# Where three lent buffers stand in the order of a weight stream's buffers

**Trace summary.** The page is one execution under the profiler, slowest core; times in us unless marked ns, Lnnn a source line. Parts: engine busy times, 40 slices in busy tenths (PEclk is TensorE's granted clock), DMA queues, the critical chain, the costliest instruction groups (busy, mean ns, idle before and its releaser), DMA issues.

```text
span 657.7 us, 6412 instructions; the slowest of 8 cores (603.6 to 657.7 us)
## 1 busy us (share of the span) xinstructions
PE 594.4 (90%) x2810; PEld 276.4 (42%) x2810; DVE 116.1 (18%) x220; ACT 89.8 (14%) x154; POOL 6.0 (1%) x16
## 2 busy tenths in 40 slices
PE   8999999999998999999998999998677787777875
PEld 6778345588433334475532333332222222222322
DVE  4482955301303001121100100000000000000001
ACT  2115652101306111100001000000000000000000
POOL 0000000000000000000000000000000000000000
PEclk9999999998999999999999799999999999999989
DMA  8999995978799999999999999999999999999993
GB/s 314 422 420 365 421 420 229 421 328 320 272 416 419 422 421 422 421 420 421 407 415 430 426 427 425 429 427 428 429 427 428 427 425 427 427 428 427 430 423 141
DMA packets 28155, 262.32 MB, mean 399 GB/s; under 512 B 3160, under 2 KB 3168, under 8 KB 5088
## 3 DMA queue, kind: packets, MB, share of 16 engines
q1 hardware_dynamic: 27072, 257.19, 93.8%
q0 software_dynamic: 1056, 4.73, 1.8%
HBM read 261.37 MB, written 0.53 MB: 398 GB/s over the span
## 4 chain that ended last, share of the span: by engine, by line
PE 67%; DMA 28%; ACT 2%; another core or an unknown queue 1%; DVE 0%; issue 0%; POOLq 0%; DVEq 0%; POOL 0%
PE ps L551 28%; DMA ring<-in_doubles 15%; PE ps L560 11%; DMA h_all<-in_doubles 8%; DMA gla_area<-in_doubles 6%; PE ps L594 4%; PE ps L663 4%; PE ps L714 2%; PE ps L850 2%; PE ps L716 2%; PE ps L833 2%; PE ps L649 2%; PE ps L573 1%; PE ps L656 1%; PE ps L784 1%
## 5 line engine op out<-in xcount | busy, mean ns | idle before, releaser
L560 PE MATMUL ps<-ring,gla_area 128*64 128x512 f32 x440 | 99.1, 596 | 13.3 <-DMA ring<-in_doubles 9.7
L551 PE MATMUL ps<-ring,h 128*64 128x512 f32 x400 | 92.8, 607 | 13.3 <-DMA ring<-in_doubles 13.3
L551 PE MATMUL ps<-ring,gla_area 128*64 128x512 f32 x272 | 63.6, 611 | 5.8 <-DMA ring<-in_doubles 5.1
L560 PEld LDWEIGHTS ps<-ring,gla_area 128*64 128x64 f32 x440 | 30.8, 137 | 75.2 <-issue 53.7
L551 PEld LDWEIGHTS ps<-ring,h 128*64 128x64 f32 x400 | 28.8, 139 | 71.7 <-issue 61.2
L1450 DVE TENSOR_SCALAR stage<-ps,stat 128x512 f32<-128x512 f32 x8 | 6.0, 750 | 241.0 <-PE ps L551 241.0
L1138 ACT ACTIVATE gla_area<-ps 128x512 f32<-128x512 f32 x8 | 4.8, 597 | 252.7 <-PE ps L573 252.7
L551 PEld LDWEIGHTS ps<-ring,gla_area 128*64 128x64 f32 x272 | 19.6, 139 | 41.9 <-issue 38.4
L551 PE MATMUL ps<-gla_area,h 128*64 128x512 f32 x128 | 29.1, 596 | 4.9 <-DMA gla_area<-in_doubles 4.9
L551 PE MATMUL ps<-ring,h_all 128*64 128x512 f32 x128 | 28.1, 595 | 0.0
L663 PE MATMUL ps<-ring,h_all 128*128 128x512 f32 x64 | 27.8, 592 | 0.0
(11 more groups left out here) (244 smaller groups left out, 521.7 us busy)
## 6 DMA issues: line engine op xcount, KB each, us to landing
ring<-in_doubles SPq DMA_DIRECT2D x40, 2048.0 KB, 47.5
ring<-in_w_in SPq DMA_DIRECT2D x31, 1024.0 KB, 14.5
gla_area<-in_doubles SPq DMA_DIRECT2D x12, 2048.0 KB, 46.3
ring<-in_xv SPq DMA_DIRECT2D x13, 1024.0 KB, 19.8
ring<-in_w_out SPq DMA_DIRECT2D x12, 1024.0 KB, 15.0
ring<-in_xq SPq DMA_DIRECT2D x12, 1024.0 KB, 11.1
ring<-in_xk SPq DMA_DIRECT2D x12, 1024.0 KB, 17.8
h_all<-in_doubles SPq DMA_DIRECT2D x6, 2048.0 KB, 43.8
```

Source lines behind the costliest of these rows:

```text
L551: mm = pe.matmul(ps[c * TOK:(c + 1) * TOK, bank, :], rows(kk), slot(s)[:, HALF * kk + c, :], start=start and kk == 0, stop=stop and kk == ...
L560: mm = pe.matmul(ps[c * TOK:(c + 1) * TOK, Y_BANK[k] + b, :], rows, slot(s)[:, HALF * b + c, :], start=start, stop=stop, tile_position=(0, ...
```

**Timings so far.**

| what | us |
| --- | --- |
| time, median of 3 runs (660.16 to 660.33) | 660.24 |
| the profiled execution's own time | 659.92 |
| its span, slowest core | 657.7 |
| PE busy | 594.4 (90%) |
| DMA, bytes moved and mean rate | 262.32 MB, 399 GB/s |
| chain that ended last: PE, DMA | 67%, 28% |
| TensorE for four slots of w_out (chain of waits, from 170.55) | 7.02 |
| TensorE for w_out slots 37 and 38 (from 178.62) | 3.58 |
| memory's load, issue to landing | 17.1 |

**Task.**

```python
h = rmsnorm(x, norm_mix_pre)
aq, ak, av, bq, bk, bv, bg, zf, zb, cx, cy = split(h @ w_in)
oa = windowed_gqa(aq, ak, av, rel_bias, attn_sink)
ob = gla_mixer(bq, bk, bv, bg, zf, zb, ...)
oc = rglru_mixer(cx, cy, conv_w, conv_b, ...)          # the recurrence
x = x + rmsnorm(concat(oa, ob, oc) @ w_out, norm_mix_post)
h = rmsnorm(x, norm_x_pre); memn = rmsnorm(mem, norm_mem)
x = x + rmsnorm(cross_attention(h, memn, xq, xk, xv, xo), norm_x_post)
h = rmsnorm(x, norm_ff_pre)
x = x + rmsnorm(square(relu(h @ w_up)) @ w_down, norm_ff_post)
```

**Change tried.** In the list of spans, LRU_KEPT is free after 24 used slots where it was 22, and the two LRU_LENT buffers after 23 where it was 20; they leave the stream at w_out's slot 39 instead of 36. By `place_slots`:

- before, slots 33 and 34 are in the lent buffers and 38 in the kept one; after, slots 37 and 38 are in the lent ones and 40 in the kept one
- after, slots 33 to 36 are in buffers that fall free with 21, 21, 22 and 23 used slots and don't wait for the recurrence; slot 37 is the first that does
- slots 41 to 53 wait for the same numbers of used slots as before
- slots 54 to 57 (xq) wait for 34, 35, 36 and 37 used slots, where they waited for 36, 37, 38 and 39; from slot 58 on the numbers are the same, apart from slots near the first pair
- LAST_LENT_SLOT is 38 where it was 34, so the memory's load waits for 39 used slots where it waited for 35

```diff
-SPANS = [(FIRST_BUFFER, 0, 1)] + [(b, 0, len(SLOTS)) for b in range(RING)] + [(GATES_BUFFER, S_CB + 5, len(SLOTS)), (LRU_KEPT, S_CB + 6, len(SLOTS))]
-SPANS += [(b, S_CB + 4, FIRST["w_out"] + 4) for b in LRU_LENT] + [(H_LENT[1], S_AK + 4, FIRST["xq"] + 10)]
+SPANS = [(FIRST_BUFFER, 0, 1)] + [(b, 0, len(SLOTS)) for b in range(RING)] + [(GATES_BUFFER, S_CB + 5, len(SLOTS)), (LRU_KEPT, S_CB + 8, len(SLOTS))]
+SPANS += [(b, S_CB + 7, FIRST["w_out"] + 7) for b in LRU_LENT] + [(H_LENT[1], S_AK + 4, FIRST["xq"] + 10)]
```

**Effect.** New time over old: 0.9982, so close to no change.

| kernel | us, median | runs |
| --- | --- | --- |
| before, beside the change | 659.83 | 20 |
| after | 658.78 | 20 |

The ratio is 0.9982, with a 95% interval of 0.9975 to 0.9989: the change takes 1.2 us (0.7 to 1.6) off the kernel. The median before, measured beside it, is 0.4 us under the 660.24 from which the prediction started. The comparison leaves out runs in which a die fell into a lower clock.

The account below looks back on a forecast made before the run. The prediction took the DMA byte stream to bound the end. Closing the hole at 95 to 110 us would bring nothing, that at 175 to 180 us 1.2 to 1.6 us: 660.2 - 1.4 = 658.8 us, range 657.6 to 660.4.

Parts of the forecast that it names:

- the end is set by the byte stream: From 180 us on, DMA engines never idle; total bytes plus earlier DMA idle time fix the end.
- the four w_out transfers ahead of the recurrence: At 95 to 110 us, four 1 MB transfers close 6.6 us of DMA idling; nothing expected at the end.
- the head start of the four xq transfers: Slots 54 to 57 go out about 3.5 us sooner, filling the DMA idling at 175 to 180 us.
- the hole at 175 us: DMA idling at 175 to 180 us: 1.15 us by busy time, 1.6 us by bytes; forecast to be filled.
- behind it nothing runs dry: After 175 to 180 us the DMA stream never idles, so 1.2 to 1.6 us reach the end.
- The memory: Load issued at 182.2 us, landing near 200, before a transpose at 201.6; slower case lands near 206, kernel 662 us.

**Why the time came out where it was forecast, and the reason did not.**

The time was forecast at 658.8 us and measured at 658.78; the forecast was a gain of 1.4 us and the measured one is 1.2. That the two agree is luck: the gain that was forecast was lost on the way, and another of nearly the same size, which was not in the forecast, took its place.

**The main cause.** The main cause is that the first transfer of w_up goes out 1.74 us sooner. The kept buffer (number 14) now takes its first slot at 24 used slots, behind buffers 8 and 9, where it took it at 22, ahead of them. The order in which these three take slots is handed on each time round the ring. Before, slots 92, 93 and 94 lay in buffers 14, 8 and 9; now they lie in 8, 9 and 14. From slot 112 on the weights come in pairs that need two neighbouring buffers, and the first pair takes 8 and 9: it can go out when 94 slots are used and not 95. That is one slot of TensorE, 1.74 us (325.65 us against 327.39, in two cores whose TensorE kept the same time), at a place where the stream has only the 4 MB issued from 317 us on outstanding. At 317 us TensorE frees a buffer again after a long stretch without one, and the queue's issue there serves as a mark for each core. Of the 1.74 us, 1.2 reach the end: from that mark to the store of the result it is 333.6 us with the pair at 94 (mean of three profiled runs) and 334.8 at 95 (three as well). With the kept buffer's place alone changed, the kernel took 658.52 us against 659.86 (0.9983), the whole gain. With everything changed but this pair held at 95, it took 659.49 us against 659.63 (ratio 1.0001) in its second timing and 658.93 against 659.86 (0.9989, 0.9978 to 1.0000) in its first. Held at 97 it took 662.57 us (1.0050): against 95, 3.4 us later at the issue and 3.3 us later at the end.

**That the end is set by the byte stream: right.** From 450 to 640 us the DMA engines move 427 GB/s while TensorE is busy 144.58 of the 190 us, and holding one transfer back by 3.4 us moved the end by 3.3. In the last 20 us TensorE's clock plays a part too, as said under what stays open. The Trainium skill, Perfetto Trace Analysis, section "Optimization Strategy", says that a kernel can have several regimes in which the most contended engine changes; this trace agrees: TensorE is busy all of 95 to 195 us (100.00 of 100 us), and from 335 to 640 us the DMA share is 1.01.

**That the four w_out transfers ahead of the recurrence bring nothing at the end: right.** Four transfers now go out ahead of the wait for the recurrence. 95 to 110 us went from 215 to 423 GB/s, and the bytes were idled away again: 135 to 140 us fell from 419 to 125 and 140 to 145 us from 292 to 97.

**That the head start of the four xq transfers closes the hole at 175 us: right.** 175 to 180 us went from 282 to 426 GB/s.

**That behind it nothing runs dry, so that 1.2 to 1.6 us reach the end: wrong, and this is the step that failed.** The forecast took the DMA engines as never idle from 180 us to the end. The page's row of slices of 16 us shows that only roughly, as its digit 9 stands for anything from 90%. A stream that is always busy can be so by a margin of a fraction of a us. From 307.8 us the queue waits 9.3 us, since TensorE spends 7.34 us on the context products of cross-attention and 0.44 us on transposes, and frees no buffer. Before, the outstanding transfers lasted for nearly all of it (391 GB/s at 314 to 323 us), and with the stream about 2 us ahead they don't (307 GB/s). Of the 1.0 MB won at 170 to 180 us, 0.8 MB are given back there, and 0.2 MB had gone at 285 to 290 us (375 GB/s and not 418), behind another 10 us without an issue. With the first pair of w_up held at 97 used slots, the kernel before took 1.0042 of its time and the change 1.0050, and both took 338.1 us from the mark at 317 us to the store: equal pair, unequal head start, no gain from it.

**The order of the buffers behind slot 58: the step that was left out.** The change's description had "the same numbers, apart from slots near the first pair", and the sum had no term for those slots. The pairs' median of 44 to 48 us from issue to landing may look like slack. But most pairs go out later, when many are outstanding; at 325 us there are only the four transfers issued from 317 us on, and the first pairs, issued up to 338 us, landed after 10 to 14 us. One number far from the first pair differs too: slot 238, the last but one, waits for 95 used slots where it was 93. It is issued at 592.8 us, when that count is long past, so it costs nothing.

**The memory.** Its load was forecast to be issued at 182.2 us, to land near 200 and to cost nothing. In core 4 after, whose TensorE was 2.4 us ahead of that of core 4 before by then, it was issued at 180.1 us and landed at 195.4, and its reader at 199.3 us waited for nothing.

**What stays open.** Adding up windows of 4 us, mean of four cores, 6 us to 298 us behind the mark at 317 us moved 124.6 MB before and with the pair held at 95, 124.8 to 124.9 MB with 94 and 123.3 with 97. At 427 GB/s those 0.2 MB are 0.5 us of the 1.2, and the 1.3 MB are 3.1 of the 3.3. The two timings of the change with the pair held at 95 have a mean ratio of 0.9995, so some 0.3 us of the gain may have another cause.

The other 0.7 us appear in the last 36 us. There TensorE works off the last pairs of w_down in groups of 3.65 us, mostly with waits of 0.7 to 1.9 us between them. It started the third pair from the end 313.3 to 313.7 us behind the mark with the first pair of w_up at 94 (twelve cores), and 313.3 to 313.8 us in the change with it held at 95 (eight cores): no difference yet. Then all of those eight waited 2.5 to 2.7 us for the next pair, which landed late, and worked on it for 5.1 to 5.4 us, as the granted clock fell (0.69 from 637 to 642.5 us in one of them). They found the last pair there without a wait, so in their last steps TensorE and no longer the stream set the time. At 94 only two of the twelve cores did that (waits of 2.1 and 2.4 us); from the mark to the store they took 334.3 and 334.5 us, nearly as long as with 95, and the other ten took 333.2 to 333.7. In the kernel before, three of the four cores show no such fall in the last 36 us and started that third pair 314.9 to 315.7 us behind the mark, late already. So what the 1.74 us are worth at the end depends on where a late landing, and a fall of the clock behind it, come. Why they come where they do, no run shows.

**What to carry to other kernels.**

Time won in a stream counts at the end only if no later place makes the stream wait for another engine: list the places where the consumer frees nothing for longer than what is outstanding lasts, and follow a head start to the first of them. Where a ring's buffers are chosen by who is free first, a small change of one place permutes the buffers for good, and any later step that wants particular ones (neighbours, here) can move by a slot; print the numbers of all slots before and after, and price every one that differs. And a time that comes out as forecast proves no reason: undo each difference by itself.

**What the runs showed of the hardware.**

**A busy share near 1 hid a thinner stream.** At 326 to 335 us the share was 1.02 both with the first pair of w_up waiting for 94 used slots (417 GB/s) and for 95 (400 GB/s). The bytes tell them apart, the share does not. The Trainium skill, Perfetto Trace Analysis, section "Identifying the Most-Contended Engine", calls the occupancy of DMA misleading since there are 16 engines, and asks for the utilization of HBM instead; these rows agree in that 417 and 400 GB/s had the same share.

**One fall of the clock comes in some cores and not in others.** Shortly before 150 us TensorE does 16 short matmuls of 64 columns in 3 us. Behind them some cores go on at the full clock and others not; by 155 us all are back at it (0.99 or 1.00 from 155 to 160 us, before and after). The granted clock is the number ahead of the DMA share; core 4 after and core 4 before:

```profile
150.00:155.00 5.00, 5.00 (x24) 4.41 (x25) 0.00 (x0) 1.65 (x2) 0.00 (x0) 1.00 1.01 397
```

```profile
150.00:155.00 5.00, 5.00 (x17) 4.05 (x18) 0.00 (x0) 1.67 (x2) 0.00 (x0) 0.66 1.00 408
```

A granted 0.66 over 5 us is a part at 1.2 GHz and a part at 2.4. It cost 1.7 us: from the queue's issue at 150.4 to that at 157.1 us it is 6.7 us in the first core, and from 151.1 to 159.5 it is 8.4 in the second. It came in two of the four cores before, in one after, and in three of four when the change was profiled again. That is more than the change is worth, so spans of single cores don't show this change, and the stretch from the issue at 317 us to the end does. The Trainium skill, TensorE: Matmul & The Clock Gate, Part 1, says that the throttled state is the default and activity releases it. The rows are in keeping with that in so far as the low clock followed the short matmuls and longer ones ended it; they don't test it, and they don't show why some cores escape.

**A longer wait for a transfer is followed by the low clock in some cores.** Near the end, behind waits of 2.5 to 2.7 us for a late pair, the next group of 16 matmuls took 5.1 to 5.4 us instead of 3.65 in all eight cores of the two profiled runs of the change with the first pair held at 95. In the kernel before, a wait of 2.59 us at 598 us was followed by a group of 3.65 us at a granted clock of 1.00.
